# A hybrid decoder layer: norm of an FFN's first eight tiles moved into the stage in front, merge gates ahead of the mixer products, weight casts in pieces

### What is the reference?

```python
# x: (16, 2048, 1024) float32; D_FF = 2816; DEPTH = 1
def _swiglu(x, w_up, w_down):
    gate, up = jnp.split(x @ w_up, 2, axis=-1)
    return (jax.nn.silu(gate) * up) @ w_down

x = x + 0.5 * _swiglu(_rms(x, ffn1_norm), ffn1_w_up, ffn1_w_down)
u = _rms(x, mix_norm)
# u @ w_in gives the queries, keys and values of two mixers, and gm, the 2 * 1024 merge gates
...  # o_nsa: compressed + selected + window attention, 8 heads of 64
...  # o_fox: causal attention with forget gates, 8 heads of 64
gate_a, gate_b = jnp.split(jax.nn.sigmoid(gm), 2, axis=-1)
merged = gate_a * (o_nsa @ w_o_nsa) + gate_b * (o_fox @ w_o_fox)
x = x + merged @ w_out
x = x + 0.5 * _swiglu(_rms(x, ffn2_norm), ffn2_w_up, ffn2_w_down)
```

### What does the change do?

Two buffers, `uT` and `oT`, now live for the whole kernel. They hold what the FFN held in `xnT` and `xa`: the normed tiles and the ring of four loaded tiles, as pieces of 512 bytes per chunk of 128 features. Every FFN but the first finds its first eight tiles normed and three chunks of its up weights loaded: for FFN 2 by the merge, for FFN 1 of the second sequence by the FFN 2 in front. In the merge the gate products come first, five banks rotate, the mixer and gate weights are loaded in another order, and the output product of a token block follows the first group of the next block. The casts of the first FFN are cut and spread over the chunks of its second half.

```diff
+        uT = sb(root, "uT", [128, 8, S])
+        oT = sb(root, "oT", [128, 8, S])
...
+        def x_ring(base):
+            return [oT[:, :, base + r * 256:base + (r + 1) * 256].bitcast(F32) for r in range(4)]
+        def by_chunk(a):
+            return a.rearrange("p (k n) -> p k n", k=8)
+        def cast_up(pool, wgu, up, w):
+            pool.dma_start(out=wgu[w % 3][:, :, :, :].rearrange("p a k n -> p (a k n)"), in_=w_d[up][w % NCH]).then_inc(s_wc[w % 3].h, 16)
...
-        def ffn_stage(f, b, src_d, dst_d, uT):
+        def ffn_stage(f, b, src_d, dst_d, wgu, next_b):
+            own0 = 0 if begin else 8
+            n_norm = 16 - own0 + (8 if next_b is not None else 0)
+            xnT = (oT if f == 0 else uT)[:, :, 0:1024]
+            next_xnT = oT[:, :, 0:1024]
+            xa = x_ring(1024)
...
+                            sp.dma_start(out=xa[i % 4], in_=by_chunk(row)).then_inc(s_xa[i % 4].h, 16)
...
-                        for i in range(8):
+                        for i in range(own0, 8):
                             load_xa(i)
...
-                        for w in range(2 * NCH):
+                        for w in range(0 if begin else 3, 2 * NCH):
...
-                            if begin and w == NCH + 1:
-                                cast_weights(pool, "A")
-                            if begin and w == NCH + 11:
-                                cast_weights(pool, "B")
+                            if begin and w > NCH:
+                                q = w - NCH - 1
+                                if q == 0:
+                                    cast_weight(pool, "A", "winF")
+                                    cast_weight(pool, "A", "winT")
+                                if 1 <= q <= 8:
+                                    cast_weight(pool, "A", "winA", q - 1)
+                                if 9 <= q <= 12:
+                                    nm = "cw1k" if q <= 10 else "cw1v"
+                                    cast_weight(pool, "A", nm, slice(64 * ((q - 9) % 2), 64 * ((q - 9) % 2) + 64))
...
+                                if q >= 13:
+                                    cast_weight(pool, "B", "winB", q - 13)
...
+                        if next_b is not None:
+                            for w in range(3):
+                                if w < 2:
+                                    pool.wait_ge(s_pu.h, s_pu.at(part_of(1, NCH - 2 + w, 1) + 1))
+                                cast_up(pool, wgu, "wup1", w)
...
-                                if B == 0:
-                                    turn_n(8 + t)
+                                if B == 0 or next_b is not None:
+                                    turn_n(8 * B + 8 + t)
...
-        def merge_stage(b, uT, oT):
+        def merge_stage(b, wgu):
+                def bank_of(n, x):
+                    return ps[(4 * n + x) % 5]
+                def tile_of(n):
+                    return None if n < 16 or n % 8 < 4 else 4 * (n // 8 - 2) + n % 8 - 4
...
+                        load_gates(0)
                         sp.dma_start(out=won[:, :, :].rearrange("p c n -> p (c n)"), in_=w_s["won"]).then_inc(s_wm.h, 16)
                         sp.dma_start(out=wof[:, :, :].rearrange("p c n -> p (c n)"), in_=w_s["wof"]).then_inc(s_wm.h, 16)
-                        sp.dma_start(out=wo[:, :, :].rearrange("p c n -> p (c n)"), in_=w_s["wout"]).then_inc(s_wm.h, 16)
+                        load_gates(1)
+                        sp.dma_start(out=wo[:, :, :].rearrange("p c n -> p (c n)"), in_=w_s["wout"]).then_inc(s_wo.h, 16)
...
+                            pe.wait_ge(s_gl[n % 2].h, s_gl[n % 2].at(16 * (n // 2 + 1)))
+                            pe.wait_ge(s_m2.h, s_m2.at(2 * n - 2))
+                            for k in range(8):
+                                i = pe.matmul(bank_of(n, 0)[:, :], gm[n % 2][:, 0, k, :], uT[:, k, tbs], start=(k == 0), stop=(k == 7))
+                            i.then_inc(s_mmm.h, 1)
+                            pe.wait_ge(s_sga.h, s_sga.at(2 * n - 1))
+                            for k in range(8):
+                                i = pe.matmul(bank_of(n, 1)[:, :], gm[n % 2][:, 1, k, :], uT[:, k, tbs], start=(k == 0), stop=(k == 7))
+                            i.then_inc(s_mmm.h, 1)
+                            if n == 0:
+                                pe.wait_ge(s_wm.h, s_wm.at(32))
+                            pe.wait_ge(s_sga.h, s_sga.at(2 * n))
+                            for c in range(4):
+                                i = pe.matmul(bank_of(n, 2)[:, :], won[:, c, fs], oT[:, c, tbs], start=(c == 0), stop=(c == 3))
+                            i.then_inc(s_own.h, 1)
+                            pe.wait_ge(s_m2.h, s_m2.at(2 * n - 1))
+                            for c in range(4):
+                                i = pe.matmul(bank_of(n, 3)[:, :], wof[:, c, fs], oT[:, 4 + c, tbs], start=(c == 0), stop=(c == 3))
+                            i.then_inc(s_own.h, 1)
...
+                        for n in range(32):
+                            group(n)
+                            if tile_of(n - 1) is not None:
+                                turn(tile_of(n - 1))
+                            if n % 8 == 0 and n > 0:
+                                put_out(n // 8 - 1)
+                        put_out(3)
...
+                            if n >= 16 and n % 8 < 4:
+                                t = n % 8
+                                act.wait_ge(s_px.h, s_px.at(64 * (n // 8 - 1)))
+                                done(act.activation(by_chunk(junk[:, :]), xp[t], AF.Square, accum_out=ss4[:, t:t + 1]))
+                                if t == 3:
+                                    act.wait_ge(s_xsn.h, s_xsn.at(4 * (n // 8 - 2)))
+                                    done(act.activation(rstd4[:, :], ss4[:, :], AF.Ln, scale=1.0 / D, bias=epsb))
+                                    act.activation(rstd4[:, :], rstd4[:, :], AF.Exp, scale=-0.5).then_inc(s_rn.h, 1)
...
+                            pool.tensor_tensor(mT[:, f, :], m1[n % 2][:, :], m2[n % 2][:, :], ALU.add).then_inc(s_mT.h, 1)
+                            if 26 <= n <= 28:
+                                cast_up(pool, wgu, "wup2", n - 26)
```

More of the change, by code:

```diff
@@ L324, in _ @@
                             load_xa(i)
+                        if not first:
+                            sp.dma_start(out=wd[:, :, :].rearrange("p c n -> p (c n)"), in_=w_s[dn]).then_inc(s_wd.h, 16)
                         for t in range(4):
@@ L344, in _ @@
                                 pool.wait_ge(s_pu.h, s_pu.at(part_of(v // NCH, v % NCH, 1) + 1))
[L345 to L346 removed]
+                            cast_up(pool, wgu, up, w)
+                            if first and not begin and w == 3:
+                                pool.dma_start(out=wd[:, 0:6, :].rearrange("p c n -> p (c n)"), in_=w_d[dn][:, 0:6144]).then_inc(s_wdc.h, 16)
@@ L372, in stats_u @@
                             act.wait_ge(s_xsu.h, s_xsu.at(i - 1))
-                            mean_square_log(xb[i % 4], rstd_u[i % 2])
+                            mean_square_log(by_chunk(xb[i % 4][:, :]), rstd_u[i % 2])
                             act.activation(rstd_u[i % 2][:, :], rstd_u[i % 2][:, :], AF.Exp, scale=-0.5).then_inc(s_ru.h, 1)
-                        for i in range(8):
+                        for i in range(own0, 8):
                             stats_n(i)
@@ L439, in gated @@
                             dve.tensor_tensor(hT[:, c, h * 512:(h + 1) * 512], ps[2 + n % 2][:, :], sg[n % 2][:, :], ALU.mult).then_inc(s_h.h, 1)
[L441 to L448, removed]
+                        if begin:
+                            scale_n(0)
+                            for t in range(8):
+                                if t < 7:
+                                    scale_n(t + 1)
+                                take_n(t)
                         for B in range(2):
@@ L489, in turn_u @@
                             m.then_inc(s_tu.h, 1)
-                        for t in range(4):
-                            turn_n(t)
+                        if begin:
+                            for t in range(4):
+                                turn_n(t)
                         for B in range(2):
@@ L543, in ffn_stage @@
             for k in range(4):
-                s_xa[k].close(64)
+                s_xa[k].close(4 * n_norm)
                 s_xb[k].close(64)
@@ L548, in ffn_stage @@
             for s in (s_rn, s_xsn, s_tn, s_en):
-                s.close(16)
+                s.close(n_norm)
             for s in (s_ru, s_xsu, s_tu, s_eu):
@@ L554, in ffn_stage @@
             s_wd.close(0 if first else 16)
-            s_wdc.close(16 * 11 if first else 0)
+            s_wdc.close(16 * n_wdc if first else 0)
             s_wdst.close(16 if first else 0)
@@ L651, in _ @@
                         if b == 0:
-                            cast_weights(pool, "G")
+                            for nm in ("won", "wof", "wout", "winG"):
```

(114 more changed lines are left out.)

241 lines of the change are left out of this document (112 added, 129 removed).

### Where does the old version spend its time?

How to read it: one execution, slowest core, us unless ns; L and a number is a source line. 1 busy time by engine, 2 the same in 40 slices (tenths; PEclk the granted TensorE clock), 3 DMA queues, 4 the chain that set the end, 5 groups by cost and what they waited for, 6 DMA issues and landing times. The chain is left out here.

```text
span 3989.1 us, 60948 instructions; the slowest of 8 cores (3947.7 to 3989.1 us)
## 1 busy us (share of the span) xinstructions
PE 3471.8 (87%) x21466; PEld 1719.1 (43%) x21466; DVE 1205.9 (30%) x2548; ACT 1454.1 (36%) x2174; POOL 394.5 (10%) x477
## 2 busy tenths in 40 slices
PE   6988987787987896999969999867888879879999
PEld 3443434454453343444434444344544534334444
DVE  2231244652411222232121422536433122222221
ACT  2121134687684112111021311437877921121110
POOL 1100020113000121000000000202120012100000
PEclk9999997899998998999989999879999989989999
DMA  9686244000002438554264342200000033374342
GB/s 203 98 212 95 64 117 68 2 2 26 12 2 96 136 119 198 97 179 79 70 199 76 116 75 74 77 2 2 2 32 7 2 131 126 124 201 78 120 77 69
DMA packets 86884, 345.29 MB, mean 87 GB/s; under 512 B 10328, under 2 KB 11640, under 8 KB 84016
## 3 DMA queue, kind: packets, MB, share of 16 engines
q0 software_dynamic: 33888, 137.20, 19.8%
q1 hardware_dynamic: 43488, 170.64, 12.8%
q10 hardware_dynamic: 9216, 33.56, 2.1%
HBM read 398.52 MB, written 78.66 MB: 120 GB/s over the span
## 5 line engine op out<-in xcount | busy, mean ns | idle before, releaser
L505 PE MATMUL ps<-xnT,wgu 128*128 128x512 bf16 x2816 | 676.4, 384 | 36.4 <-DMA wgu<-wup 20.4
L509 PE MATMUL ps<-xnT,wgu 128*128 128x512 bf16 x2816 | 668.4, 380 | 1.4 <-DVE hT L439 1.4
L533 PE MATMUL ps<-wd,hT 128*128 128x512 bf16 x2816 | 617.2, 380 | 0.0
L383 ACT ACTIVATE sg<-ps 128x512 f32<-128x512 f32 x352 | 210.0, 597 | 1018.5 <-PE ps L505 997.6
L439 DVE TENSOR_TENSOR hT<-ps,sg 128x512 bf16<-128x512 f32 x352 | 243.0, 691 | 959.2 <-PE ps L509 954.1
L951 ACT ACTIVATE Pt<-ps 128x1024 bf16<-128x1024 f32 x444 | 437.6, 1022 | 137.2 <-PE ps L920 54.9
L505 PEld LDWEIGHTS ps<-xnT,wgu 128*128 128x128 bf16 x2816 | 276.5, 99 | 373.5 <-issue 51.7
L509 PEld LDWEIGHTS ps<-xnT,wgu 128*128 128x128 bf16 x2816 | 276.4, 98 | 338.8 <-issue 10.8
L533 PEld LDWEIGHTS ps<-wd,hT 128*128 128x128 bf16 x2816 | 274.4, 98 | 323.9 <-issue 2.1
L1239 ACT ACTIVATE Pt<-ps 128x1024 bf16<-128x1024 f32 (+1 forms) x320 | 268.5, 893 | 37.0 <-PE ps L1194 23.7
L345 POOL DMA_DIRECT2D wgu<-wup x176 | 93.2, 530 | 1645.2 <-PE ps L509 1530.8
(11 more groups left out here) (184 smaller groups left out, 3647.9 us busy)
## 6 DMA issues: line engine op xcount, KB each, us to landing
wgu<-wup POOLq DMA_DIRECT2D x176, 512.0 KB, 5.3
gm<-winG_b SPq DMA_DIRECT2D x64, 512.0 KB, 3.8
xa<-x SPq DMA_DIRECT2D x32, 512.0 KB, 12.0
xb<-x SPq DMA_DIRECT2D x32, 512.0 KB, 4.2
x1s<-xb ACTq DMA_DIRECT2D x32, 512.0 KB, 2.7
xr<-x1s SPq DMA_DIRECT2D x32, 512.0 KB, 4.7
x1s<-xr POOLq DMA_DIRECT2D x32, 512.0 KB, 4.4
xa<-x1s SPq DMA_DIRECT2D x32, 512.0 KB, 9.8
```

The source lines that it names most:

```text
L383: act.activation(sg[n % 2][:, :], ps[n % 2][:, :], AF.Silu).then_inc(s_sg.h, 1)
L505: i = pe.matmul(ps[n % 2][:, :], wgu[u][:, 0, k, :], xT[:, k, :], start=(k == 0), stop=(k == 7))
L509: i = pe.matmul(ps[2 + n % 2][:, :], wgu[u][:, 1, k, :], xT[:, k, :], start=(k == 0), stop=(k == 7))
L533: i = pe.matmul(ps[4 + dh][:, :], hT[:, c, t * 128:(t + 1) * 128], wd[:, c, dh * 512:(dh + 1) * 512], start=(c == 0), stop=(c == NCH - 1))
```

### How fast was the old version?

| what | value |
|---|---|
| time, median of 3 | 3986.92 us (3982.56 to 4185.28) |
| the profiled execution | 3990.65 us, span of its slowest core (core 1) 3989.1 us |
| PE busy | 3471.8 us, 87% of the span |
| PE weight loads, DVE, ACT, POOL | 43%, 30%, 36%, 10% |
| mean granted TensorE clock, core 1 | 0.948 |
| HBM | 398.52 MB read, 78.66 MB written |

### Did it help?

New time over old: 0.9684, so faster.

The change makes the kernel faster: the ratio to before is 0.9684, 95% interval [0.9666, 0.9702]. The kernel after took 3858.99 and 3861.68 us, about 3860 us in the middle, against 3986.92 us: about 127 us less, 31 us fewer than the 158 us forecast. (Runs in which the cores of a die ran at a lower clock are left out on both sides, so this is not the median of all runs.)

What follows compares the result with a forecast made beforehand. TensorE was taken to bound the kernel, busy 3471.8 of 3989.1 us. Savings of 76 + 56 + 14 + 24 - 4 = 166 us, less 8 us for new waits, gave 3829 us, range 3795 to 3870 us.

Steps and rivals of the forecast that it cites:

- The seams into an FFN: At the three seams between a stage and the next FFN, idle TensorE time falls 25 us each, 76 us in all.
- The merge's blocks: In each merge, the output product a group later closes three of four 8.4 us bubbles: about 28 us, 56 us in all.
- Gate weights first at the merge's head: At the merge's head TensorE waits 14.2 us for weights; loading gate weights alone first saves 14 us in both merges.
- Casts in pieces: In the first FFN, waits of 15.4 and 12.1 us come from the burst of casts; cutting it saves 24 us.
- The slower start: In the first FFN, the ring's 512-byte pieces make the first loads slower, giving about 4 us back.
- 8 us for new waits: Inside the merge, ScalarE changes between sigmoid and logarithm; 8 us taken off the gain for new waits.
- The rival: 512-byte loads and norm work delay merge and down products; stages give back seam gains: 3940 us, within 2%, chance 0.05.

### Why was the prediction right in its time and wrong in two of its causes?

The forecast was 3829 us with a range of 3795 to 3870 us; about 3860 us were measured, 127 us under the time before. The main cause of the gain is the idle time of TensorE that the change took away at two places, between stages and inside the merge. With the norm of the first eight tiles put back into each FFN the kernel took about 3950 us, 90 us more; with two residual buffers in place of four in the merge it took 3922 us, 62 us more, of which 12 us are waits for gate weights that this run itself made.

- **The seams into an FFN were forecast at 25 us each, 76 us in all.** Right. From the last output product to the third gate group passed 44.9 us before and 14.2 us after, 30.8 us less, of which 3.6 us are transposes that moved into the stage in front: 27 us for this seam. The three together went from 133.9 to 42.9 us, 81 us less without the transposes that moved. The idle time left was forecast at 9 us with the slow clock; it was 5.72 us and 3.41 us for the first eight matmuls in place of 1.89 us. The 90 us of the run with the norm put back have also 14.7 us more of waits for up weights in them and 10.3 us less of waits for gate weights.
- **The merge's blocks were forecast 28 us shorter per merge because the output product comes a group later.** The size was right: a block went from 63.7 to 55.25 us. The cause was wrong. With the output product put back right behind its own block the kernel took only 8 us more, and a block 56.3 us. What had held TensorE was mostly the residual sum: the kernel before had two buffers for it, so that the third tile of a block waited for the store of the first, and the change has four. Of 8.4 us per block 1.9 us were the wait for the sum of the mixers, 3.2 to 3.9 us the wait for the residual inside the product, 0.9 to 1.3 us the same wait behind it, and most of the rest matmuls at half clock after it (16 took 5.30 us, at full clock 3.6 us). Two buffers put back alone brought the wait inside the product back, 28.1 us in eight times. The gates ahead and the fifth bank were not put back alone, so what they add to this is not shown. The forecast read the bubble as one thing and gave it to the change with the fitting name. It also left out what the merge now takes in: from first matmul to last output product the two merges together became only 40.3 us shorter, with 16 transposed tiles (7.1 us) and two waits for gate weights of 6.74 and 5.46 us in them.
- **Gate weights first at the merge's head, 14 us.** Right by the rows, though no run put it back: the waits there went from 14.83 to 5.77 + 2.11 us, and from 13.58 to 6.41 us.
- **Casts in pieces, 24 us.** Right: with the two bursts put back the kernel took 24 us more, and both waits were back, as 13.28 and 15.61 us. The stage as a whole became only 6.4 us shorter, since it starts later and has a new wait of 10.71 us.
- **The slower start, 4 us.** Too small: the first gate group came 9.5 us later (43.26 against 33.76 us). Pieces of 2,048 in place of 512 bytes took back 2 us of it; the rest stays open.
- **8 us for new waits, put down to ScalarE's change of function in the merge.** This is the step that failed. No wait of TensorE for a sigmoid shows in the merge after. But the change also moved large transfers beside the steady loads: the load of the down weights (5,632 KB) from the start of the stage to 29 to 34 us into it, their store from the end of the first half into the second, and the first three chunks of up weights into the last groups of the merge. With these moved away again, and nothing else, the kernel took 3818 us, 42 us less, and so less than the forecast 3829 us. So the term for new waits should have been some 42 us, not 8. A chunk of gate and up weights is used every 6.9 us; beside the load of the down weights it landed in 12.9 us, and each of the four transfers of down weights ended in a wait of 5.5 to 10.7 us with 1.6 to 2.1 us of slow clock behind it.

The rival was that every stage gives back what its seam won, through the 512-byte pieces and the norm's work on VectorE and ScalarE. It held in part, by another mechanism. From their third gate group to their end the three FFNs behind the first took 29.7 us more than before, 3 us of it transposes. But this was the transfers' place: with the large transfers moved away, and pieces and norm left as they were, the two FFNs of sequence 2 took 478.6 and 458.4 us from there on, against 479.0 and 458.2 us before and 484.5 and 466.4 us after the change. FFN 2 of sequence 1 came half way back, to 461 us from 469.4 us, where it had taken 453.4 us before.

Cut in this way, the spans of the two profiled executions add up. The three seams became 91.1 us shorter, the merges 40.3 us, the attention stages with the waits at the merges' heads 23.7 us and the first FFN 6.4 us, and the other three FFNs 29.7 us longer. That makes the 131.7 us between the spans. The single runs do not add up so well. The 90 us for the norm, 62 us for the buffers, 24 us for the casts, 8 us for the order and 14 us at the merges' heads, less 9.5 us at the start, make 188.5 us, where 127 + 42 = 169 us were there to win; the runs with two buffers and with the norm put back held up weight loads as well. That the time fell into the range is partly luck: the seams and the merge gave what was forecast, or more, and what the forecast missed of the new waits, 42 against 8 us, took the time to within 10 us of the upper end of the range.

### What carries over to other kernels?

When idle time at a seam is filled, transfers that hid in it do not vanish: list every large DMA with the work it now runs beside, and let it run where chunks in store cover the stream beside it, not where each chunk has only a few microseconds to land. Take a bubble apart by its releasers, row by row, before giving it to a change in order; more buffers may be the part that counts. And price a new start by the time until its loads land, not by their bytes: here the first gate group came 9.5 us later for the same bytes.

### What did the runs show of the hardware?

- DMAs of different engines' queues slow each other down. While SP's load of 5,632 KB ran for 25.3 us, POOL's 512 KB chunks took 12.9 us in the median. With that load moved to the head of the stage the chunks behind it took 5.3 us. The Trainium skill says this in "DMA: Bandwidth & Descriptors", section "Issuing engines are not separate DMA queues": DMAs from scalar, sync or gpsimd end on the same 16 engines and interleave. The trace agrees. The busy time around the wait of 10.71 us in the first FFN, beside the store of 5,632 KB, kernel after (from:to in us, length, then PE, weight loads, DVE, ACT and POOL busy, granted clock, DMA share, GB/s):

```profile
320.00:333.00 13.00, 13.00 (x62) 5.88 (x60) 2.51 (x4) 2.39 (x4) 2.08 (x4) 1.00 1.01 267
333.00:344.00 11.00, 0.38 (x2) 0.00 (x0) 0.69 (x1) 0.00 (x0) 1.04 (x2) 0.73 0.96 219
344.00:348.00 4.00, 3.91 (x10) 1.43 (x11) 0.00 (x0) 0.18 (x1) 0.00 (x0) 0.50 0.99 146
```

- The DMA engines are busy all through the wait, and the clock granted to TensorE behind it is 0.50, the lower of its two levels (1.2 of 2.4 GHz): ten matmuls in 4 us. Behind the waits of 5.5 to 10.7 us in the FFNs, at the seams and in the merges the slow clock cost another 1.3 to 2.4 us each, at a seam (3.41 us for eight matmuls after 5.72 us of idle, in place of 1.89 us) as in an FFN (3.57 us after 10.71 us). A short wait can do it too. Of two waits for up weights 9 us apart, of 2.27 and 2.14 us, the first left the clock as it was (1.89 us for eight matmuls) and the second did not (3.50 us).
- Eight loads of 512 KB took SP 32.60 us from the first to the last issue with pieces of 512 bytes, 31.28 us with 2,048 and 20.85 us with 4,096. The longest single issue was 16.2 us with 512 bytes, 1.5 us with 2,048 and 1.4 us with 4,096. The Trainium skill names 512 bytes as the smallest transfer for full rate ("DMA: Bandwidth & Descriptors", section "Specifications"). That four times larger pieces shortened the stretch by only 1.3 us is in line with it; the step to 4,096 bytes is not, and was not looked into further.
